# Finer waits around the first recurrent scan, two pieces of work moved to other places on VectorE, and an ungated expert fetch, in a hybrid mixer and mixture-of-experts layer

### What is the reference?

```python
def hybrid_mixer(h, ...):
    z = h @ w_in                                    # 1024 -> 5376 columns
    q, k, v, xr, gr, u, gates = jnp.split(z, cuts, axis=-1)
    o_attn = window_attention(q, k, v, attn_sink)
    xc = centred_dwconv(xr, conv_w, conv_b)
    h_f = rg_lru_dir(xc, w_r[0], ..., False)        # r, i = sigmoid(xc @ w + b); log_a = -8 r softplus(-lam)
    h_b = rg_lru_dir(xc, w_r[1], ..., True)         # h[t] = a h[t-1] + sqrt(1 - a*a) * (i * xc), a = exp(log_a)
    o_lru = jax.nn.gelu(gr) * (h_f + h_b)
    hr_f, hi_f = s5_dir(u by 32 groups of 16, ..., False)   # complex states, 64 for each group
    hr_b, hi_b = s5_dir(u by 32 groups of 16, ..., True)
    y = (hr_f + hr_b) @ c_re - (hi_f + hi_b) @ c_im + d_skip * u
    zg = jax.nn.gelu(y) @ w_glu + b_glu
    o_ssm = zg[..., :512] * jax.nn.sigmoid(zg[..., 512:])
    g = jax.nn.sigmoid(gates)
    mixed = sum over the branches b of (branch_b @ w_branch[b]) * g_b
    return mixed @ w_out

x = x + hybrid_mixer(rms_norm(x, norm1_g), ...)
x = x + hier_moe(rms_norm(x, norm2_g), ...)         # 4 groups of 4 experts, 256 hidden columns each
return rms_norm(x, final_norm_g)
```

### Which lines change?

There are four pieces. (1) The gates of recurrent tiles 1 to 3: ScalarE no longer waits for the previous tile's output (`lru_out`) before the first Sigmoid. The Sigmoids of r wait for nothing new, those of i wait until the previous tile's scans are done (`lru_scanned`, a new semaphore), and only Tanh, which writes l_v, waits for `lru_out`. (2) In the first tile's scan step VectorE makes the low part of the slab after `u1` (that of `gr1`) before the scans, where it was after them, and the low part of the slab after `u2` (that of `u3`) between the scans and the output, where it was after the output. (3) The forward output matrices of tile 1 are made by VectorE, ahead of the lag kernels of tile 0, where GpSimd made them after its scan; GpSimd keeps tiles 2 and 3. The copy of the backward states comes before the gating of columns 2 and 3, where it came after. (4) The fetch of w1 and w3 of expert 3 no longer waits for the first gather of token rows.

```diff
@@ semaphores
-        lru_ta, lru_s, lru_out = sem("lru_ta"), sem("lru_s"), sem("lru_out")
+        lru_ta, lru_s, lru_scanned, lru_out = sem("lru_ta"), sem("lru_s"), sem("lru_scanned"), sem("lru_out")
@@ SyncE
             sp.wait_ge(h2_out, 16 * NT)
-            sp.wait_ge(xg_in[0], 16)
             expert_w13(3, 3)
             sp.wait_ge(w13_lo, KC)
             expert_w13(4, 0)
@@ GpSimd, after its scan
             pool.wait_ge(full["big"], BIG.index(("pv", KT - 1)) + 1)
-            for ct in range(1, CT):
+            for ct in range(2, CT):
                 b = ct % 2
-                if ct >= 2:
-                    pool.wait_ge(full["big"], BIG.index(("y1", ct - 2, 1)) + 1)
+                pool.wait_ge(full["big"], BIG.index(("y1", ct - 2, 1)) + 1)
...
-                pool.wait_ge(cp_ready, ct)
+                pool.wait_ge(cp_ready, ct - 1)
@@ TensorE, ssm_kernels(ct)
-                if ct:
-                    pe.wait_ge(cp_ready, ct)
+                if ct >= 2:
+                    pe.wait_ge(cp_ready, ct - 1)
@@ ScalarE, lru_gates(ct)
-                if ct:
-
-                    act_e.wait_ge(lru_out, ct)
-                else:
+                if ct == 0:
                     act_e.wait_ge(cl_ready, 2)
                 for w, dst, row in ((0, l_r, R_BR), (1, l_i, R_BI)):
+                    if ct and w:
+                        act_e.wait_ge(lru_scanned, ct)
                     for d in range(2):
...
                 for f, dst, rate in ((ACT.Exp, l_a, cl), (ACT.Tanh, l_v, clh)):
+                    if ct and f == ACT.Tanh:
+                        act_e.wait_ge(lru_out, ct)
@@ VectorE, lru_scans(ct)
+                if ct == 0:
+                    rest_of(("u", 1))
                 dve.wait_ge(lru_s, ct + 1)
...
                 link(nc.vector.tensor_tensor_scan(l_v[:, 1, ::-1], l_a[:, 1, ::-1], l_i[:, 1, ::-1], 0.0, MUL, ADD))
+                dve.nop().then_inc(lru_scanned, 1)
                 if ct == 0:
-                    rest_of(("u", 1))
+                    rest_of(("u", 2))
                 link(tt(l_v[:, 0, :], l_v[:, 0, :], l_v[:, 1, :], ADD))
@@ VectorE, order of the early part
-                if step in work and arg != ("u", 1):
+                if step in work and arg not in (("u", 1), ("u", 2)):
@@ VectorE, order after attention
                         if d == 3:
                             output_matrices_back(1)
+                            backward_states()
                         gated(0, d - 1)
                         gated(0, d)
...
                         if step == "K":
+                            if ct == 0:
+                                output_matrices_back(1, (0,))
                             lag_kernels(ct)
...
-                        if step == "R":
-                            backward_states()
```

### What did one profiled run look like?

One profiled execution on the slowest core, in us unless ns is written; L12 is line 12 of the kernel. 1 busy time (PEld: TensorE's weight loads), 2 busy tenths in 40 slices (PEclk: granted clock), 3 DMA queues, 4 the chain that ended last, 5 costly groups with the idle time before them and its releaser, 6 DMA issues.

```text
span 783.4 us, 10567 instructions
## 1 busy us (share of the span) xinstructions
PE 691.6 (88%) x3642; PEld 506.1 (65%) x3642; DVE 475.5 (61%) x800; ACT 351.0 (45%) x524; POOL 302.5 (39%) x407
## 2 busy tenths in 40 slices
PE   2999499988899999979999999999899899989940
PEld 2877377776676768857877777455686566666610
DVE  4799744875665658775642246112678477776618
ACT  5337468654666552114324431112255455565403
POOL 2495716442777778854600200000252232322100
PEclk9899799999999999989999999999899999999985
DMA  7331131202110222333243793310629999999336
GB/s 239 89 104 55 54 82 28 56 28 82 54 54 28 81 67 69 81 95 95 58 105 97 219 338 133 107 54 27 196 60 333 339 337 323 325 333 339 142 118 256
DMA packets 113682, 111.21 MB, mean 142 GB/s; under 512 B 15651, under 2 KB 101823, under 8 KB 113576
## 3 DMA queue, kind: packets, MB, share of 16 engines
q1 hardware_dynamic: 106944, 100.15, 40.5%
q0 software_dynamic: 6144, 9.95, 3.9%
q10 hardware_dynamic: 552, 0.56, 0.2%
HBM read 103.96 MB, written 12.66 MB: 149 GB/s over the span
## 4 chain that ended last, share of the span: by engine, by line
PE 46%; DVE 15%; issue 11%; POOL 10%; SPq 8%; DMA 6%; ACT 2%; POOLq 1%; DVEq 0%
PE big L847 7%; PE big L1107 7%; PE big L849 7%; PE big L848 7%; SPq L603 5%; POOL X L729 4%; DMA r<-in_moe_w 4%; SPq L607 3%; PE big L1194 3%; POOL X L725 3%; PE tp L828 3%; PE big L1042 2%; DVE w13l L2057 2%; PE tp L1133 1%; PE sc L1173 1%
## 5 line engine op out<-in xcount | busy, mean ns | idle before, releaser
L847 PE MATMUL big<-hnh,wh 128*128 128x512 f32 x336 | 136.3, 406 | 11.8 <-ACT r L1331 10.4
L848 PE MATMUL big<-hnl,wh 128*128 128x512 f32 x336 | 133.0, 396 | 0.0
L849 PE MATMUL big<-hnh,wl 128*128 128x512 f32 x336 | 132.9, 395 | 0.0
L492 DVE TENSOR_TENSOR wl<-wraw,wh 128x1024 fp32r<-128x1024 f32 x52 | 69.1, 1331 | 45.0 <-ACT wh L1272 43.6
L1272 ACT ACTIVATE wh<-wraw 128x1024 fp32r<-128x1024 f32 x58 | 60.6, 1052 | 57.3 <-PE big L849 30.8
L847 PEld LDWEIGHTS big<-hnh,wh 128*128 128x128 f32 x336 | 64.4, 192 | 33.6 <-issue 16.9
L849 PEld LDWEIGHTS big<-hnh,wl 128*128 128x128 f32 x336 | 64.2, 191 | 14.1
L848 PEld LDWEIGHTS big<-hnl,wh 128*128 128x128 f32 x336 | 64.4, 192 | 12.6
L1194 PE MATMUL big<-r,late 128*128 128x512 f32 x128 | 59.8, 611 | 9.6 <-DMA r<-in_moe_w 8.3
L1107 PE MATMUL big<-r,mix 128*128 128x512 f32 x128 | 57.8, 597 | 1.8 <-DVE mix L1805 1.5
L1171 PE MATMUL sc<-w13h,xgTh 128*128 128x512 f32 x128 | 51.5, 402 | 0.5 <-DVE xgTl L2085 0.4
(11 more groups left out here) (333 smaller groups left out, 1463.4 us busy)
## 6 DMA issues: line engine op xcount, KB each, us to landing
r<-in_moe_w SPq DMA_DIRECT2D x32, 1024.0 KB, 13.9
wraw<-in_w_in SPq DMA_DIRECT2D x38, 512.0 KB, 3.7
act<-in_moe_w SPq DMA_DIRECT2D x8, 1024.0 KB, 11.4
h<-in_moe_w SPq DMA_DIRECT2D x8, 1024.0 KB, 11.2
wraw<-in_w_branch SPq DMA_DIRECT2D x8, 512.0 KB, 3.6
r<-in_w_out SPq DMA_DIRECT2D x8, 512.0 KB, 8.3
r<-in_x SPq DMA_DIRECT2D x4, 512.0 KB, 6.2
wraw<-in_w_in SPq DMA_DIRECT2D x8, 256.0 KB, 3.4
```

The costliest lines, as they stand in the source:

```text
L492: tensor_tensor(wl[:, m % 2, :], wraw[:, m % WR, :], wh[:, m % 2, :].bitcast(f32), SUB).then_inc(lo_done(m)[0], 1)
L847: mmul(bank[:, :], w[0][:, k, :], rhs[0][:, k, :], start=(k == 0), stop=False)
L848: mmul(bank[:, :], w[0][:, k, :], rhs[1][:, k, :], start=False, stop=False)
L849: ins = mmul(bank[:, :], w[1][:, k, :], rhs[0][:, k, :], start=False, stop=(k == ks - 1))
```

### What were the times without the change?

| | |
|---|---|
| time, median of 3 runs | 786.75 us (782.29 to 787.61) |
| the profiled execution | 785.07 us, span 783.4 us |
| TensorE busy (page, part 1) | 691.6 us, 88% |
| VectorE, ScalarE, GpSimd busy | 475.5, 351.0, 302.5 us |
| granted TensorE clock, mean | 0.962 of full speed |
| DMA, 600 to 720 us of the span (windows) | 0.97 to 1.03 of the 16 engines, 328 to 348 GB/s |
| landing of one 512 KB store of `hn2_rows`, median (part 6) | 2.6 us |

### What was predicted before the run?

The prediction took TensorE to set the pace up to about 560 us and full DMA engines in the expert stage; gains of 7.5, 5 and 3 us summed to 15.5, rounded down for an unseen wait: 772 us, range 765 to 780.

### Did it help?

Run time went down by 2.6%.

The changed kernel takes 765.26 us (764.59 to 765.63), against 786.91 us before in the same comparison: ratio 0.9743, 95% interval 0.9714 to 0.9773. That is 21.6 us less, where 14.75 were forecast (786.75 to 772).

| landmark | before | after | gained up to it | gained since the last |
|---|---|---|---|---|
| ScalarE evicts the slab of u0, ahead of every piece of the change | 56.45 | 53.37 | 3.1 | 3.1 (no forecast) |
| GpSimd starts the state scan | 188.80 | 183.62 | 5.2 | 2.1 (forecast 7.5) |
| last store of `hn2_rows` issued | 573.95 | 562.59 | 11.4 | 6.2 (forecast 5) |
| end of the span | 783.4 | 763.2 | 20.2 | 8.8 (forecast 3) |

The account below looks back on a forecast made before the run.

Parts of the forecast that it names:

- the expert term: Expert stage: expert 3's earlier fetch lets 4 MB through before expert 5's fetch, against 3 MB; 3 us of full queue gained.
- the prediction's 596.4: Expert stage: the time in us, near 596.4, at which expert 5's fetch was said to become possible.
- The feared cost of the early fetch: Near 580 us: expert 3's fetch competes with index loads and gathers and holds up expert 2; no separate size given.
- The first stall: TensorE's 10.4 us wait for ScalarE's Sigmoid of tile 1, plus 2.6 us of halved clock; about 7.5 of 13 us gained.
- The second stall: TensorE's 5.7 us wait for GpSimd's output matrices of tile 1; next low part perhaps 1 us later; gain 5 us.
- The way to the other side: Expert 3's fetch delays expert 2, VectorE's added work delays copies and slabs; stalls return as others, time 790 us.

### Why the change gained more than forecast

**Main cause.** The change took 21.6 us off, and the largest part is the earlier fetch of expert 3: alone it brought the kernel from 785.13 to 776.74 us, 8.4 us less. The forward output matrices of tile 1 on VectorE, with the earlier state copy, brought 6.9 us alone, and the finer waits of the recurrent gates with the two low parts 4.2 us.

The forecast of 772 us, with a range of 765 to 780, came as near as it did partly by luck: the fetch's term was some 5 us too small and that of the output matrices 2 us, while that of the gates was 3 us too large. The measured 765.26 us lies at the fast end of the range, 0.3 us inside it.

**The step that failed: the size of the expert term.** The prediction gave the fetch 3 us. It said that full DMA engines set the pace of the experts, which held for the kernel before, and it let the queue run dry after 4 MB, since the fetch of expert 5 could not begin before about 596.4 us. That moment was misread. A slot opens when the low parts of the expert in it are made, and those of expert 1, for which expert 5 waits, ended at 588.16 + 2.35 = 590.5 us in the kernel before; the four operations at 591.45 to 596.42 us are expert 2's. The rows of VectorE before (`w13l` is the low part of an expert's weights):

```profile
588.16 2.35 DVE L2057 TENSOR_TENSOR w13l<-r,w13h 128x1024 fp32r<-128x1024 f32 x2
591.45 3.50 DVE L2057 TENSOR_TENSOR w13l<-act,w13h 128x1024 fp32r<-128x1024 f32 x3
595.19 1.22 DVE L2057 TENSOR_TENSOR w13l<-act,w13h 128x1024 fp32r<-128x1024 f32 x1
```

The input tile tells the experts apart: `r` holds experts 0 and 1, `act` expert 2. The chain of waits joins the end of expert 2's parts, at 596.42 us, to the next piece on SyncE's queue; that is the prediction's 596.4, and it is not the release. With 590.5, 4 MB begun at 576.6 us and taking some 12.7 us at 330 GB/s (an estimate from the windows of before) end near 589.3, about 1 us before the slot opens: hardly a gap, and the whole stream moves forward. In the changed kernel the slot opened at 579.2 us, and the queue did not run dry: in every 2 us from 572 to 588 the share of busy DMA is 1.09 to 1.15 (1 stands for all 16 engines; the profile's share can come out above it).

```profile
578.00:580.00 2.00, 2.00 (x10) 1.65 (x10) 1.86 (x7) 1.53 (x2) 1.70 (x2) 1.00 1.09 348
```

**What the runs show in its place.** The stream of weights is as long as before and starts earlier. Before, it ran from 587.18 us until the last weights that TensorE waited for, at 725.56 us, 138.4 us; in the changed kernel from 566.70 to about 705.5 us, 138.8 us. The start moved by 20.5 us, of which 11.4 had come from the stages ahead; the other 9.1 us are the fetch's own, and the end of the kernel kept 8.8 of them. With the fetch alone changed, the store to the end of the kernel took 201.2 us in place of 209.5.

```profile
711.33 14.23 DMA r<-in_moe_w
725.56 0.23 issue
725.79 3.67 PE big L1194 x8
```

(chain of waits, before), and the same matmuls on TensorE's timeline in the changed kernel:

```profile
705.50 3.67 PE L1192 MATMUL big<-r,late 128*128 128x512 f32 x8 [0.20 <-DMA r<-in_moe_w]
```

The share of busy DMA does not show the difference. Windows of 40 us (length, busy PE, PEld, DVE, ACT, POOL, clock, DMA share, GB/s), before and after:

```profile
600.00:640.00 40.00, 36.53 (x152) 25.37 (x151) 26.20 (x31) 21.97 (x29) 10.89 (x11) 0.96 1.01 341
```

```profile
600.00:640.00 40.00, 40.00 (x170) 28.08 (x169) 29.82 (x36) 24.34 (x33) 13.44 (x13) 1.00 1.00 346
```

The DMA engines are full in both; TensorE is busy for 36.5 us of 40 in one and for all 40 in the other. What differs is the lead of the weights, and it is used up on the way: the issues of one w2 fetch on SyncE's queue in the changed kernel take longer and longer, from 0.37 to 6.31 us; this reads as a queue that fills ahead of them.

```profile
588.23 0.37 SPq L607 DMA_DIRECT2D r<-in_moe_w  x1
...
638.44 1.57 SPq L607 DMA_DIRECT2D r<-in_moe_w  x1
...
678.46 6.31 SPq L607 DMA_DIRECT2D r<-in_moe_w  x1
```

In the changed kernel, where TensorE is busy throughout from 600 to 680 us, the experts come 10.0 us apart. Where the weights set the pace, they came 11.1 us apart (before, five gaps from 660.69 to 716.11 us). By these two figures a lead of 9 us lasts some eight experts (an estimate), and in the run it lasted nearly to the end: 0.4 us of waits are left. With the fetch held back until the first index loads had landed, the stream began 3.8 us later after the store, the gaps grew to between 10.2 and 11.6 us late in the stage, and 2.8 us of waits on the weights returned, while the wait for the rows of expert 2 went; the time rose by 1.4 us, within the overlap of the intervals. The feared cost of the early fetch is real but small: the first gather was issued 8.4 us after the index loads began, where it had been 4.0, and TensorE waited 2.3 us for expert 2's rows.

**The first stall: one wait overlooked, the size too large.** The prediction had 13 us there: 10.4 us of waiting for ScalarE's Sigmoid and 2.6 of slow clock. It set against them new waits of 2.7 us on the low part of u3 and 2.5 us on that of k, which left about 7.5 us, and it took the low part of gr1 for ready in time. With the finer waits and the two moved low parts alone, the profiled execution came out so: a wait of 2.9 us on u3, 0.3 us on k, none on gr1, and the state scan 7.5 us earlier; but the median of ten runs fell by 4.2 us only. In the profile of the whole change gr1's low part came 2.6 us late and u3's 3.1 us late, and k's came in time. The matmuls right behind both waits ran at the lower clock level, 0.63 us each in place of 0.39, so the slow clock was not won back. The state scan began 5.2 us earlier there, but 3.1 us of this stood already at the eviction of u0's slab, ahead of every piece of the change, where the granted clock between 28 and 32 us was 0.62 before and 1.00 after; 2.1 us are left for this part. In a second profile of the changed kernel 3.7 us are left (5.2 less 1.5). Why the clock differed there is not shown.

What sets this stretch is VectorE, which works beside GpSimd: in the changed kernel its scans took 2.0 us each there. With six GpSimd operations held until the scans were done they took 1.22 us, the clock stayed at 1.00 between 80 and 100 us, and the kernel took 761.6 us, against 765.26 without the hold. GpSimd is slower too: its operations took 1.9 to 2.1 us there, and 1.10 to 1.27 us from 107.4 to 114.8 us, where VectorE is idle. The Trainium skill, page "SBUF — State Buffer", section "SBUF: two separate sides", says that VectorE and GpSimd share one pair of ports under an exclusive lock, for which a VectorE operation with two SBUF inputs contends with a GpSimd operation that reads SBUF. The trace agrees in so far as both engines slow down together, VectorE's operations to 2.0 to 2.2 us beside GpSimd from 1.22 us without it; that a lock of ports does it, no run here shows.

Why the kernel with this part alone varies from 775.9 to 783.6 us is argued and not shown. In the profile of the whole change TensorE and GpSimd were 3 us ahead near 65 us and VectorE only 1.1, so that GpSimd's matrices met more of VectorE's convolutions, and the scans ended later (88.1 us) than with this part alone (86.6 us).

**The second stall: right, a little too small.** The prediction had 5 us for making tile 1's output matrices on VectorE (5.7 of waiting on GpSimd, less 1 for a later low part, a little clock). This part alone gave 6.9 us, and the profiles 6.2 us between the state scan and the last store. The new wait measured 1.0 us as forecast. The clock can be the rest: between 340 and 350 us it was 0.75 before and is 1.00 now.

**The way to the other side.** The prediction named as the strongest way to a slower kernel that the stalls come back as others. They did in part: 8.1 us of waits on low parts (1.0 before) in place of 16.1 us on ScalarE and GpSimd.

### What carries over to other kernels?

Where the DMA queue is full from end to end, ask when its stream starts and what it waits for: an early microsecond there is worth nearly one at the end (9.1 us gave 8.8), until the consumer is the slower of the two. To find the moment when a slot is free, count the operations that the wait names and tell them apart by their input tile; the piece before it in the chain of waits need not be the one that released it. When a wait is taken away, look for the next operation in order on the engine that feeds it, and at which engine works beside that one.

### What did the hardware show unexpectedly?

Short waits were followed by a slower clock as well: in the changed kernel waits of 2.6 and 3.1 us on low parts were each followed, a few matmuls after TensorE restarted, by matmuls of 0.63 us in place of 0.39 (clock 0.83 between 80 and 100 us); with GpSimd held, where the waits there were 1.1 and 1.9 us, the clock stayed at 1.00. The first 53 us, the same work in both kernels, differed by 3.1 us between two profiles, with the clock at 0.62 and at 1.00 from 28 to 32 us. Four index loads of 1 KB, which took 4.0 us until the first gather beside an idle queue, took 8.4 us beside 2 MB of weights.
